# Two norms of the second block: plain transposes of x, with the token factor multiplied in on the products

### Which function is being tuned?

```python
def rms_norm(x, w):
    y = x * lax.rsqrt(jnp.mean(x * x, axis=-1, keepdims=True) + EPS)
    return y * w

x = x + jnp.concatenate([y_a, y_g], axis=-1) @ w_out
h = rms_norm(x, norm_ffn_w)                                   # "norm3"
u = causal_depthwise_conv(h @ w_ffn_up, w_ffn_conv, b_ffn_conv)   # 3 taps along the tokens
u_gate, u_val = jnp.split(u, 2, axis=-1)
x = x + (jax.nn.gelu(u_gate) * u_val) @ w_ffn_down
h = rms_norm(x, norm_ple_w)                                   # "norm4"
x = x + jax.nn.sigmoid(h @ w_ple_gate) * (p @ w_ple_proj)
return rms_norm(x, final_norm_w)
```

### What does the change do?

At both norms x is transposed as it is, with the gain multiplied in when it is split, and the transposes of a column block move into the products of the next block. The token factor is multiplied in behind the products: for the up products with a row of factors, the same in all partitions (`rbc`), by one more VectorE operation on each group before the taps; for the last gate as the scale of the sigmoid. The loops of `mix_out2` and of the second `down2` are written out. The first two halves of the up products fill one pair of PSUM banks first (`late_pair`). At `down2` the sum to x comes before the last weight split of its block.

```diff
@@ helpers
+        def split_pair_act(act, stage, hi, b, gain):
+            act.wait_ge(bank_full[b % 4], filled(stage, b % 4, b // 4))
+            for k in range(2):
+                f = 2 * b + k
+                nc.scalar.activation(hi[:, f, :], bank[:, b % 4, k * TOK:(k + 1) * TOK],
+                                     ACT.Identity, scale=gain[:, f:f + 1]
+                                     ).then_inc(sem(f"{stage}_hi"), 1)
+        def split_pair_dve(dve, stage, hi, lo, b, gain):
+            dve.wait_ge(sem(f"{stage}_hi"), 2 * b + 2)
+            for k in range(2):
+                f = 2 * b + k
+                ins = nc.vector.scalar_tensor_tensor(
+                    lo[:, f, :], bank[:, b % 4, k * TOK:(k + 1) * TOK], gain[:, f:f + 1],
+                    hi[:, f, :].bitcast(F32), ALU.mult, ALU.subtract)
+            ins.then_inc(bank_free[b % 4], 1)
...
@@ up_products (TensorE)
+            if g == 0 and (not ready or late_pair is not None):
+                early = 0 if late_pair is None else 1 - late_pair
+                for n in (early, 1 - early):
+                    pe.wait_ge(psum_free[n], ph.free(i, n))
                     for idx in range(start, start + 2):
...
+                        half(idx, (2 * n, 2 * n + 1), n != early)
...
@@ VectorE, norm3
+            split_w_lo(dve, plan.up2[0], 0, 4, 8)
+            dve.wait_ge(bank_full[0], filled("rbc3", 0))
+            nc.vector.tensor_copy(rbc[:], bank[:, 0, 0:TOK]).then_inc(bank_free[0], 1)
+            dve.wait_ge(bank_free[0], emptied("rbc3", 0))
...
@@ VectorE, up2_dve, each group of each turn
                         nc.vector.tensor_tensor(conv_in, (pairs if g == 0 else bank)[:, :, 0:TOK], conv_in,
-                                                ALU.add).then_inc(sem("conv_in"), 1)
-                        dve.wait_ge(sem("conv_in"), 2 * (g0 + i) + g + 1)
+                                                ALU.add).then_inc(sem("conv_sum"), 1)
+                        dve.wait_ge(sem("conv_sum"), 2 * (g0 + i) + g + 1)
+                        nc.vector.tensor_tensor(conv_in, conv_in, rbc[:].unsqueeze(1).to_broadcast([P, 4, TOK]),
+                                                ALU.mult).then_inc(sem("conv_in"), 1)
...
                         dst = (act_g, act_u)[g]
+                        dve.wait_ge(sem("conv_in"), 2 * (g0 + i) + g + 1)
                         dve.wait_ge(sem("conv_tap2"), 8 * (g0 + i) + 4 * g + 4)
...
@@ VectorE, down2 of the second part
+                for c in range(D // COLS):
+                    i, g = divmod(c, 2)
+                    split_w_lo(dve, ph, i, *span(ph, g, part=(0, 3)))
+                    if c:
+                        for b in (2 * c - 2, 2 * c - 1):
+                            split_pair_dve(dve, "norm4", h_hi, h_lo, b, gain)
+                    split_w_lo(dve, ph, i, *span(ph, g, part=(3, 2 * n - 1)))
+                    dve.wait_ge(w_used, ph.done(i, g))
+                    xs = x[:, :, c * COLS:(c + 1) * COLS]
+                    nc.vector.tensor_tensor(xs, xs, psum[g][:], ALU.add).then_inc(psum_free[g], 1)
+                    split_w_lo(dve, ph, i, *span(ph, g, part=(2 * n - 1, 2 * n)))
...
@@ ScalarE, the last gate
-                nc.scalar.activation(sig_p[:, g % 2], psum[g % 2][:], ACT.Sigmoid).then_inc(psum_free[g % 2], 1)
+                for t in range(TT):
+                    ins = nc.scalar.activation(sig_p[:, g % 2, t], psum[g % 2][:, t, :], ACT.Sigmoid,
+                                               scale=stats[:, 6, 2 + t:3 + t])
+                ins.then_inc(psum_free[g % 2], 1)
...
@@ TensorE
+            def columns_pe(ph, stage, c):
+                pe.wait_ge(psum_free[ph.pair[c % 2]], ph.freed(c // 2, c % 2))
+                for b in (2 * c, 2 * c + 1):
+                    transpose_pair_pe(pe, stage, x, b)
...
+            columns_pe(ph, "norm3", 3)
+            up_products(pe, plan.up2[0], 0, 0, "up2_0", ready="norm3", part=(0, 5), late_pair=0)
             pe.wait_ge(sem("normed"), 8)
-            normed_products(pe, plan.up2[0], "norm3", 5, up="up2_0")
+            pe.wait_ge(bank_free[0], fill("rbc3", 0))
+            for t in range(TT):
+                mm = pe.matmul(bank[:, 0, t * P:(t + 1) * P], ones[:], diag[:, t, :], start=(t == 0),
+                               stop=(t == 1), skip_group_check=True)
+            mm.then_inc(bank_full[0], 1)
+            up_products(pe, plan.up2[0], 0, 0, "up2_0", ready="norm3", part=(5, 8))
...
+                    products(pe, ph, i, g, hid_hi, hid_lo, hidden=hidden, part=(0, 3))
+                    if c:
+                        columns_pe(ph, "norm4", c - 1)
+                    products(pe, ph, i, g, hid_hi, hid_lo, hidden=hidden, part=(3, 2 * n))
             proj_products(pe, 1)
-            pe.wait_ge(sem("normed"), 10)
-            normed_products(pe, plan.ple, "norm4", 6)
+            columns_pe(ph, "norm4", 3)
+            products(pe, plan.ple, 0, 0, h_hi, h_lo, ready="norm4")
```

More of the change, by code:

```diff
@@ L349, in bank_uses @@
     return uses + [
-        ("norm3", (2, 2, 2, 2)), ("up2_0", (FFN_PARTS[0][1],) * 4),
+        ("norm3", (2, 2, 2, 2)), ("rbc3", (1, 0, 0, 0)), ("up2_0", (FFN_PARTS[0][1],) * 4),
         ("up2_1", (FFN_PARTS[1][1],) * 4),
@@ L432, in build_program @@
         ends = sb("ends", [P, 2, 8, TOK // CHUNK])
+        rbc = sb("rbc", [P, TOK])
         ARENA_KB = 66
@@ L950, in transpose_pair_pe, with up_products @@
             mm.then_inc(bank_full[b % 4], 1)
-        def up_products(pe, ph, i, g, stage, ready=None, part=(0, 8)):
+        def up_products(pe, ph, i, g, stage, ready=None, part=(0, 8), late_pair=None):
             region = pairs if g == 0 else bank
             if part[0] == 0:
-                if g == 0 and ready:
+                if g == 0 and ready and late_pair is None:
                     for n in range(2):
@@ L964, in up_products, with half @@
             start, stop = (ph.end[g - 1] if g else 0), ph.end[g]
-            def half(idx, fs):
+            def half(idx, fs, used=True):
                 _, slot, inc, m, *_ = ph.half(i, idx)
@@ L979, in half @@
                                        start=False, stop=last, skip_group_check=True)
-                if 3 in fs:
+                if used:
                     mm.then_inc(w_used, inc)
-            if g == 0 and not ready:
-                for fs in ((0, 1), (2, 3)):
-                    pe.wait_ge(psum_free[fs[0] // 2], ph.free(i, fs[0] // 2))
+            if g == 0 and (not ready or late_pair is not None):
+                early = 0 if late_pair is None else 1 - late_pair
+                for n in (early, 1 - early):
+                    pe.wait_ge(psum_free[n], ph.free(i, n))
                     for idx in range(start, start + 2):
-                        half(idx, fs)
+                        if ready:
+                            tile_ready(pe, ready, ph.halves[idx][3] // 2)
+                        half(idx, (2 * n, 2 * n + 1), n != early)
                 part = (2, part[1])
@@ L1797, in _ @@
             ph = plan.mix_out2
[L1798 to L1807, removed]
-            split_w_hi(act, plan.up2[0], 0, 0, 2)
-            for j in range(2):
-                proj_act(0, j)
-            split_act(act, "norm3", h_hi, KD, gain_of("norm_ffn_w_2"), between=plan.up2[0], ahead=2)
+            gain = gain_of("norm_ffn_w_2")
+            for c in range(D // COLS):
+                i, g = divmod(c, 2)
+                split_w_hi(act, ph, i, *span(ph, g, part=(0, 2)))
+                if c in (1, 2):
+                    for b in (2 * c - 2, 2 * c - 1):
+                        split_pair_act(act, "norm3", h_hi, b, gain)
+                split_w_hi(act, ph, i, *span(ph, g, part=(2, 4)))
+                act.wait_ge(psum_free[ph.pair[g]], ph.freed(i, g))
+                for t in range(TT):
+                    nc.scalar.activation(junk[:, t * COLS:(t + 1) * COLS], x[:, t, c * COLS:(c + 1) * COLS],
+                                         ACT.Square, accum_out=part_sq[:, 0, t, c:c + 1]
+                                         ).then_inc(sem("part_squares5"), 1)
+                act.wait_ge(sem("part_squares5"), 2 * (c + 1))
+            split_w_hi(act, plan.up2[0], 0, 0, 2)
+            act.wait_ge(w_used, ph.done(1, 1))
+            proj_act(0, 0)
+            for b in (4, 5):
+                split_pair_act(act, "norm3", h_hi, b, gain)
+            proj_act(0, 1)
+            split_w_hi(act, plan.up2[0], 0, 2, 4)
+            for b in (6, 7):
+                split_pair_act(act, "norm3", h_hi, b, gain)
+            split_w_hi(act, plan.up2[0], 0, 4, 8)
             for part, (g0, n) in enumerate(FFN_PARTS):
@@ L1841, in _ @@
                 ph = plan.down2[part]
[L1842 to L1852, removed]
+                if part == 0:
+                    with turns(act, ph.iters) as i:
+                        for g in range(2):
+                            split_w_hi(act, ph, i, *span(ph, g))
+                    continue
```

(116 more changed lines are left out.)

### Where does the old version spend its time?

How to read it: one execution, slowest core, us unless ns; L and a number is a source line. 1 busy time by engine, 2 the same in 40 slices (tenths; PEclk the granted TensorE clock), 3 DMA queues, 4 the chain that set the end, 5 groups by cost and what they waited for, 6 DMA issues and landing times.

```text
span 2821.5 us, 39097 instructions
## 1 busy us (share of the span) xinstructions
PE 2723.0 (97%) x14831; PEld 2344.1 (83%) x14831; DVE 1811.1 (64%) x2011; ACT 1294.5 (46%) x1553; POOL 290.9 (10%) x161
## 2 busy tenths in 40 slices
PE   4899999999999999999997999999999999999998
PEld 4798888788788888888886989878888888888887
DVE  7976779689965556555566444656666654666555
ACT  2356554334444444444444445635555533555454
POOL 2010121100001100001000000100113210131100
PEclk8899999999999999999998999999999999999999
DMA  9975646598945567755567554445555565555553
GB/s 373 347 267 192 217 145 224 193 334 300 336 134 194 187 200 253 249 183 184 187 239 243 165 169 154 152 154 173 186 184 188 179 208 187 186 185 187 194 180 133
DMA packets 299520, 588.68 MB, mean 209 GB/s; under 512 B 12282, under 2 KB 19438, under 8 KB 298510
## 3 DMA queue, kind: packets, MB, share of 16 engines
q1 hardware_dynamic: 292816, 577.84, 60.3%
q10 hardware_dynamic: 6590, 9.27, 1.0%
HBM read 584.98 MB, written 2.10 MB: 208 GB/s over the span
## 4 chain that ended last, share of the span: by engine, by line
PE 89%; DVE 6%; issue 2%; ACT 1%; DMA 1%; POOL 0%; SPq 0%; DVEq 0%; POOLq 0%; ACTq 0%; PEldq 0%
PE psum L782 13%; PE psum L786 13%; PE psum L784 13%; PE bank L975 12%; PE psum L975 11%; PE bank L978 6%; PE psum L978 6%; PE psum L793 2%; PE psum L797 2%; PE psum L795 2%; DVE ada_acc L866 2%; PE bank L948 2%; DVE w_lo L740 1%; DVE mod_acc L651 1%; PE bank L2551 1%
## 5 line engine op out<-in xcount | busy, mean ns | idle before, releaser
L740 DVE TENSOR_TENSOR w_lo<-raw,w_hi 128x1024 fp32r<-128x1024 f32 x912 | 1161.5, 1291 | 825.8 <-ACT w_hi L728 815.9
L728 ACT ACTIVATE w_hi<-raw 128x1024 fp32r<-128x1024 f32 x912 | 953.1, 1054 | 1268.0 <-PE psum L786 571.2
L975 PE MATMUL psum<-h_both,w_hi 128*128 128x512 f32 x1408 | 494.8, 395 | 0.7 <-DVE x L2331 0.7
L975 PE MATMUL bank<-h_both,w_hi 128*128 128x512 f32 x1408 | 493.4, 394 | 0.0
L978 PE MATMUL bank<-h_both,w_lo 128*128 128x256 f32 x1408 | 394.8, 280 | 0.0
L978 PE MATMUL psum<-h_both,w_lo 128*128 128x256 f32 x1408 | 394.7, 280 | 0.0
L782 PE MATMUL psum<-w_hi,h_both 128*128 128x512 f32 x880 | 346.9, 394 | 3.4 <-DVE w_lo L740 1.5
L786 PE MATMUL psum<-w_hi,h_both 128*128 128x512 f32 x880 | 342.8, 390 | 0.0
L784 PE MATMUL psum<-w_lo,h_both 128*128 128x512 f32 x880 | 342.6, 389 | 0.0
L975 PEld LDWEIGHTS psum<-h_both,w_hi 128*128 128x128 f32 x1408 | 263.9, 187 | 62.2 <-DVE x L2331 1.1
L975 PEld LDWEIGHTS bank<-h_both,w_hi 128*128 128x128 f32 x1408 | 263.9, 187 | 61.5
(11 more groups left out here) (356 smaller groups left out, 3182.8 us busy)
## 6 DMA issues: line engine op xcount, KB each, us to landing
raw<-in_w_in_dram SPq DMA_DIRECT2D x120, 1024.0 KB, 5.2
raw<-in_w_ffn_in_dram SPq DMA_DIRECT2D x88, 1024.0 KB, 5.1
raw<-in_w_ffn_up_dram SPq DMA_DIRECT2D x88, 1024.0 KB, 5.1
raw<-in_w_ada_dram SPq DMA_DIRECT2D x64, 1024.0 KB, 5.3
raw<-in_w_ffn_out_dram SPq DMA_DIRECT2D x44, 1024.0 KB, 5.2
raw<-in_w_ffn_down_dram SPq DMA_DIRECT2D x44, 1024.0 KB, 5.1
ada_raw<-in_w_ada_dram SPq DMA_DIRECT2D x64, 512.0 KB, 8.3
raw<-in_w_out_dram SPq DMA_DIRECT2D x32, 1024.0 KB, 5.3
```

Source lines behind the costliest of these rows:

```text
L728: nc.scalar.activation(w_hi[:, slot, :, 0:ncol], raw[:, rs, 2 * h:2 * h + 2, 0:ncol], ACT.Copy).then_inc(split_hi, inc)
L740: nc.vector.tensor_tensor(w_lo[:, slot, :, 0:ncol], raw[:, rs, 2 * h:2 * h + 2, 0:ncol], w_hi[:, slot, :, 0:ncol].bitcast(F32), ALU.subtra ...
L975: pe.matmul(region[:, f, :].rearrange("p (s t) -> p s t", s=2), w_hi[:, slot, kk, cols_], h_both[:, :, k, :], start=first, stop=False, ski ...
```

### How fast was the old version?

| | before |
|---|---|
| time, median of 3 runs | 2825.94 us |
| span of the profiled execution | 2821.5 us |
| TensorE busy (PE) | 2723.0 us, 97% |
| VectorE busy (DVE) | 1811.1 us, 64% |
| ScalarE busy (ACT) | 1294.5 us, 46% |
| GpSimd busy (POOL) | 290.9 us, 10% |
| share of the chain that ended last | PE 89%, DVE 6% |

### What was expected?

The prediction took TensorE, busy 97% of the span, to bound the kernel. Its terms, 15 us lost in the up turns + 0.3 - 1, gave some 14 us on 2825.9: 2840 us, range 2832 to 2847 us.

### Did it help?

The edit cost 0.59% of the run time.

The changed kernel takes 2838.99 us (median of four runs, 2836.13 to 2841.95), the kernel before in the same series 2823.86 us (2817.82 to 2827.49): a ratio of 1.0059, 95% interval 1.0044 to 1.0074. It is slower by about 15 us. The forecast time and direction held. The two terms behind them did not: the loss in the up turns was about 23 us where 15 was expected, and the gain of the rest of the change about 8 us where less than 1 was expected.

What follows compares the result with a forecast made beforehand.

Steps and rivals of the forecast that it cites:

- The forecast time and direction: Whole kernel: 2840 us, from 2825.9 us; slower by over 0.2% was given a chance of 0.85.
- the loss in the up turns: Up products, eleven turns: TensorE waits 1.6 us more a turn, 17.6 us, or about 15 us with later turns' extra room.
- the gain of the rest of the change: At the norms: about 1 us off at the last norm, some 0.3 us put back at the first.
- The cause of the slowdown: Up products: an added 128x1024 multiply per group amid the serial chain delays the weight splits that TensorE needs.
- the room: Up products: time from a split being ready to TensorE's use, 0.25 us behind the gate group, 0.75 us behind the value group.
- a push of 1.3 us: Chain behind each group of up products: the added multiply with its wait delays the weight split by about 1.3 us.
- The guess that the last five turns have more room: Later five up turns: seemingly a quarter us more room in each group, lowering the loss from 17.6 to about 15 us.
- the price of a transpose: Norms: a plain transpose costs what one by the diagonal costs (1.75 us for 16, 3.57 us for 32), so no gain.
- the wait of 0.76 us for the sum to x ahead of the last norm: Last norm: this 0.76 us wait goes, since the residual sum now comes before a weight split.
- the one of 0.3 us for the token factor: Last norm: the wait for the factor goes too, about 0.3 us.
- the two products for the factor row: First norm: two products and the copy for the factor row put some 0.3 us back.
- 15 - 1: Forecast sum: 15 us lost in the up turns, 0.3 us put back, 1 us gained at the last norm: some 14 us.

### Why the forecast held, and which of its terms were wrong

**The cause of the slowdown is the one forecast, and the runs show it.** Each of the 22 groups of up products is followed by a serial chain: a copy on ScalarE, an add on VectorE, a tap of the convolution on ScalarE, eight taps on VectorE, and then VectorE's split of the weights (`w_lo`) that TensorE needs for the fifth of the next group's eight halves. The change puts a multiply of 128x1024, 1.22 us, behind the add, and the chain now ends after TensorE has run out of split weights. From add to add a group grew from 22.18 to 23.42 us. With the multiply left out the changed kernel took 2813.5 us instead of 2839.0; with the multiply alone put into the kernel before, 2849.9 us instead of 2821.6.

**It costs by its place, not by its work.** With the same multiply moved to a pause between weight splits, the kernel took 2816.7 us, some 20 us less than in the chain. VectorE's share of busy time, 64% before and 65% after, could not have told this; the time between the end of the split and its use could.

**The loss was sized too low: 15 us forecast, about 23 measured.** From the first add of the up stage to the last it is 21.4 us more, and the last group's wait, which falls into the down products, brings about another 1 (0.89 us are listed). The forecast took for each chain the room, which is the time between the end of the split and its use, as 0.25 us behind the gate group and 0.75 us behind the value group, and let the rest of a push of 1.3 us become waiting: 1.05 and 0.55 us. The groups behind both chains lost about 1.2 us each in the first six turns.

Three things failed. First, the room of 0.75 us was read in the first turn, which is written out ahead of the loop. In a turn of the loop the add starts at 2201.83 us and the split at 2208.86, 7.03 us later, where the first turn needs 6.65 (2024.40 to 2031.05), so the room is some 0.4 us less. Second, a wait costs more than its length: behind a wait of 0.74 us the `w_hi` matmul starts 1.24 us after the one before it (2173.48 to 2174.72) where 0.35 is the rule, 0.89 us lost; it then takes 0.50 us instead of 0.39, and the next one starts 0.46 us after it, 0.11 us more. Third, behind a wait the products can run at a slower step: in 14 of the 18 whole stretches between two such waits the `w_hi` matmuls start 0.353 us apart instead of 0.347, which is 0.2 us over the half of a group that lies between the wait and the next chain. For the group shown, 0.89, 0.11 and 0.2 us add up to its loss of 1.2 us.

The guess that the last five turns have more room was right, and the step tells why: there the kernel before runs at 0.353 us, 22.61 us a group instead of 22.18, without a multiply, and the loss is some 0.85 us a group (22.61 to 23.46 us).

**The gain was sized far too low: less than 1 us forecast, about 8 measured.** The step that failed is the price of a transpose. The forecast said that a plain one costs what one by the diagonal costs, since 16 took 1.75 us and 32 took 3.57 us. But the profile counts records, not tiles: these were 16 records for 16 tiles and 32 records for 16 tiles. A float32 product with the diagonal leaves two records for a tile, a plain transpose one; the two norms have 64 records after where they had 128, at 0.11 us each: 7 us. The other terms were seen and about right: the wait of 0.76 us for the sum to x ahead of the last norm is gone, as is the one of 0.3 us for the token factor, and the two products for the factor row put 0.36 us between two others. These terms come to some 7.7 us, and the changed kernel without its multiply shows a ratio of 0.9973 to the kernel before, 7.6 us. No run has the transposes alone, so their 7 us stand on the traces' price.

The page "TensorE: Matmul & The Clock Gate" of the Trainium skill (section "Terms") says that transpose mode is four times faster for float32, but not against what. Against the product with a diagonal this case has a factor of two, not four: four tiles take 0.81 us by the diagonal and eight tiles 0.79 us plain.

**So the sum came out by two errors that cancel.** 15 - 1 and 23 - 8 are both near 15 us, and 2840 us was forecast where 2839 was measured; that the time came so close was luck. A time that holds is no proof of its terms; leaving out the one disputed operation was what separated them.

### What carries over to other kernels?

Where one engine is busy without a gap, look for the chains that feed it and read how much earlier each ends than it is used, in a turn of the loop and not in the first one: room of 0.3 to 0.4 us does not take in an operation of 1.2 us, though the engine that runs it idles a third of the time. A factor that is moved off one path is paid where it lands, so ask first whether it lands in a serial chain. When prices are compared by count, check against the code how many records one operation leaves.

### What did the runs show of the hardware?

- A plain float32 transpose of 128x128 on TensorE takes half the time of the product with a diagonal matrix: one record of some 0.1 us a tile against two (eight tiles in 0.79 us, four in 0.81 us).
- With two multiplies in the chain TensorE waits about 2 us a group (38.6 us in 20 waits), and in nine of 20 intervals its clock falls: after a wait of 2.15 us the granted clock is 0.51, the lower level of 1.2 GHz, from 2160 to 2163 us, and such an interval is about 1.6 us longer. The waits of 0.7 us of the changed kernel leave the granted clock at 1.00 throughout the turns from 2142 to 2235 us. The page "TensorE: Matmul & The Clock Gate" of the Trainium skill (section "Part 1: The HAM clock gate") has half rate as the idle state, and the trace agrees with 0.51.
- The same products run at one of two steps at the full granted clock of 1.00: their `w_hi` matmuls start 0.347 or 0.353 us apart. In the kernel before the groups take 22.18 us in the first six turns and 22.61 us in the last five, which begin behind a wait of 0.73 us (at 2378.07 us); in the changed kernel the step can be another one behind each wait; with the multiply off the chain it changes at a break of about 0.1 us. In the up products of both kernels it stays between two waits. The runs don't show what sets it.
